# The gate matrix in memory: from token chunks to expert groups

## The chip, the cores and the metric

The kernel runs on one core of one Trainium2 chip. The metric is the device time of the whole kernel in microseconds (us). The kernel before was timed three times: a median of 2418.63 us, from 2416.98 to 2431.54.

## The reference, cut to what matters

The program is one inference step of a hybrid decoder layer for 512 prompt tokens and 64 sample tokens, with a width of 1024. First come two sequence mixers (mLSTM and RWKV-7) and their output product. Then comes the part that this case is about, a PEER mixer with 16384 experts. Each token picks 16 experts in each of 8 heads and gets a softmax gate for each pick:

```
idx = i1 * N_KEYS + i2
gate = jax.nn.softmax(cv, axis=-1)
act = gelu(einsum('bhkd,bd->bhk', u_emb[idx], xb))
out = einsum('bhk,bhkd->bd', gate * act, v_emb[idx])
```

For the prompt's first 448 tokens the kernel does not gather experts. It computes the dot products of all 16384 experts with all 448 tokens, takes the GELU of each, multiplies by a gate matrix (16384 experts by 448 tokens, zero nearly everywhere) and sums over the experts with dense products. The last 128 tokens (64 prompt tokens and the 64 sample tokens) gather their own rows of `peer_u` and `peer_v`.

## The kernel before, in words

There is no scheduler: each engine's program is written out by hand, runs in order, and waits on semaphores. The PEER part has two stages.

**The dots stage.** The experts come in 64 groups of 256. For group g, SP loads `u_raw` (1 MB, two buffers), ScalarE copies it to `u_hi` (L852), VectorE subtracts to get `u_lo` (L1949), and TensorE does 24 matmuls for each half of the group (`dots`, L1404). ScalarE takes the GELU of each half into `actb` (L860), and its DMA queue stores it to `act_scratch` (`store_acts`, L865). Beside this TensorE builds the gate matrix four tokens at a time (`gate_quad`, L1413, a "quad") from one-hot tiles that VectorE makes: `hot_b` (L2003) and `hot_e` (L2006) for two quads at once, `hot_a` (L2010) for each quad. ScalarE copies each quad from PSUM into `gst` (`copy_quad`, L881). A token tile of 128 tokens has 32 quads over 16 groups, so two quads a group; the last tile of 64 tokens has four quads a group. After each eight quads, so 32 tokens, one half of `gst` is full, with 128 x 32 values (16 KB) in each of 128 partitions. ScalarE then issues its store, 2 MB (L886), and there are 14 of these. The instruction that follows a gate store in ScalarE's program is always the activation store of that group (L865), and then come the copy to `u_hi` for the group after next and the next GELU. In a tile the gate stores stand behind the groups at positions 3, 7, 11 and 15; VectorE's program then works on what the code calls j = 4, 8, 12 of that tile, or j = 0 of the next. GpSimd gathers rows for the last 128 tokens all along, and VectorE reduces them (L1955, `sample_dot`).

**The sums stage.** The experts come in 32 groups of 512. For each one SP issues three loads (`load_group`): the activations `wts` (896 KB, L446), the gate values `gring` (896 KB, L447) and the rows of `peer_v` (2 MB, L448), into two buffers. VectorE multiplies `wts` by `gring` (L2188) and splits, ScalarE splits the other halves (L919, L921), and TensorE does 96 matmuls a group (L1462). Before the first group SP waits for all stores of activations and gates (L442, L443).

The gate matrix in memory, `gate_scratch`, is laid out by token chunk c: 14 blocks of 128 partitions x 128 expert columns x 32 tokens. A store fills one block, which is contiguous. A load of group g reads, for each partition, 4 expert columns x 32 tokens (512 bytes) from each of the 14 blocks, that is 14 x 128 = 1792 pieces of 512 bytes.

Of the kernel before, what the change touches and what calls it, by code (L numbers as in the profile page):

```python
# [31 lines left out]
GE = 4  # L32
EG = NE // 128 // GE
# [13 lines left out]
GC = 32  # L47
NCH = DS // GC
# [13 lines left out]
def hybrid_step(nc, xT_d, x_d, par_d, small_d, conv0_d, shift0_d, cn0_d, s0_d, w_in, w2_d, a2_d, g2_d,  # L62
                w_out, gffn_d, gfin_d, w_q, sub_d, pu, pu_rows, pv,
                y_o, cn_p_o, m_o, conv_o, s_p_o, shift_o, cn_s_o, s_s_o):
    f32 = mybir.dt.float32
# [8 lines left out]
    with ctx:  # L74
        def sb(name, shape, dt=f32, scope=ctx):
            return scope.enter_context(nc.sbuf_tensor(name, shape, dt))

        def sem(name):
            return ctx.enter_context(nc.semaphore(name))
# [157 lines left out]
        gst = sb("gst", [128, 2, 128, GC], scope=first)  # L237
# [37 lines left out]
        pe_sc.close()  # L275
        x1_d = nc.dram_tensor("residual_scratch", [NT, D], f32, kind="Internal").ap()
        act_d = nc.dram_tensor("act_scratch", [EG, 128, GE * DS], f32, kind="Internal").ap()
        gate_d = nc.dram_tensor("gate_scratch", [NCH, 128, 128, GC], f32, kind="Internal").ap()

        def pcol(name, t):  # L280
            return par[:, PCOL[name] + t:PCOL[name] + t + 1]
# [10 lines left out]
        s_gst = [sem("gates_stored0"), sem("gates_stored1")]  # L292
# [11 lines left out]
        def S(name):  # L304

            if name not in held:
                held[name] = sem(name)
            return held[name]
# [48 lines left out]
        def _(sp):  # L357
# [90 lines left out]
                sp.dma_start(v_raw[:, q, :].rearrange("p (e d) -> p e d", e=GE), v_src).then_inc(s_v[q], 16)  # L448

            pv_g = pv.rearrange("(g e p) d -> g p e d", e=GE, p=128)  # L450
            gate_v = gate_d.rearrange("c p (g e) t -> g p c (e t)", e=GE)
            for q in range(2):
                load_group(q, pv_g[q], act_d[q], gate_v[q])
            with sp.Fori(0, EG // 2 - 1) as i:
                for q in range(2):
# [4 lines left out]
                    g = bass.ds(i * 2 + (2 + q), 1)  # L460
# [113 lines left out]
        def _(act):  # L574
# [179 lines left out]
            for p in range(4):  # L754
                step, rest = beside(p, prep, post)
                y = XP[p % 2]["y"]
                for tiles in GROUPS:
                    n = TILES[tiles[0]][1]
# [114 lines left out]
            def copy_quad(quad):  # L873

                k, c = quad % 16, quad // 8
                o = 4 * (k % 8)
                if k % 8 == 0:

                    act.wait_ge(s_gst[c % 2], 16 * (c // 2 + 1))
                act.wait_ge(S("gmat_done"), quad + 1)  # L880
                act.activation(gst[:, c % 2, :, o:o + 4].rearrange("p a t -> p t a"),  # L881
                               bank[5 + k % 2][:, :].rearrange("p (t a) -> p t a", t=4), ACT.Copy
                               ).then_inc(S("gmat_copied"), 1)
                if k % 8 == 7:
                    act.wait_ge(S("gmat_copied"), 2 + quad + 1)
                    act.dma_start(gate_d[c], gst[:, c % 2, :, :]).then_inc(s_gst[c % 2], 16)  # L886

            split_u(0)
            for g in range(HEAD0):
# [8 lines left out]
            for g in range(HEAD0, UG):  # L898
                if g + 1 < UG:
                    split_u(g + 1)  # L900
                for e in range(GU):
                    gelu_tile(g, e)
                    if g < G0[4]:
                        copy_quad(2 * (g - HEAD0) + e)
                    else:
                        for r in range(2):
                            copy_quad(96 + 4 * (g - G0[4]) + 2 * e + r)
                store_acts(g)
                if g - 8 in G0[1:4]:
                    pos = G0[1:4].index(g - 8) + 2  # L910
                    shift_exp(pos, ORDER[pos])
# [1377 lines left out]
```

## Time and profile before

| what | value |
|---|---|
| median of three runs | 2418.63 us |
| time of the profiled execution | 2413.2 us |
| its span, first to last instruction | 2411.1 us |
| TensorE busy | 2197.0 us (91%) |
| VectorE busy | 1531.7 us (64%) |
| ScalarE busy | 719.1 us (30%) |
| mean granted TensorE clock | 0.929 |
| dots stage on TensorE | about 990 to 1713 us |
| hand-over to the sums stage | about 1713 to 1757.5 us |
| sums stage on TensorE | 1757.5 to 2382.7 us |

The profile is one execution; its time is 5.4 us under the median of the runs shown. The chain of waits names the work whose end set the end of the kernel; a stretch in which it is TensorE alone can only get longer by a new wait. The time of a DMA issue is how long the issuing engine's queue was held by it; from issue to landing is told apart from it. Queue q10 carries what ScalarE issues, q1 what SP issues and q0 GpSimd's gathers.

### The profile page before, as it was taken

How to read it: one execution, taken by the hardware profiler on the slowest of the kernel's cores; microseconds unless marked ns; L12 is line 12 of the kernel's file. 1: busy time of each engine (PE TensorE's matmuls, PEld its weight loads, DVE VectorE, ACT ScalarE, POOL GpSimd, SP SyncE). 2: the span in 40 equal slices, each digit the busy share in tenths (PEclk: the TensorE clock that was granted, in tenths of full speed). 3: DMA queues.
4: the chain of work that ended last, by engine and by line, in shares of the span. 5: the costliest groups of instructions: out<-in, count | busy, mean ns of one | idle time of the engine just before them, and what ended most of it. 6: DMA issues, size and time to landing. Idle time of an engine off the chain costs nothing.

```text
span 2411.1 us, 34896 instructions
## 1 busy us (share of the span) xinstructions
PE 2197.0 (91%) x14115; PEld 1800.9 (75%) x14115; DVE 1531.7 (64%) x2738; ACT 719.1 (30%) x875; POOL 394.3 (16%) x346
## 2 busy tenths in 40 slices
PE   5999997777679999899999999999489999999995
PEld 2545565665565477788988989988379999999995
DVE  1113355564652278897888888888477676666674
ACT  1212233232220200233454454454222222222221
POOL 3000000000000000003222222223133333333330
PEclk8999997686688999999999999999789999999998
DMA  5111110000201311246787787787788888888872
GB/s 174 64 42 43 48 38 4 2 7 1 76 7 45 135 36 70 93 172 243 260 302 281 261 303 282 259 301 280 286 307 301 308 311 309 312 313 314 313 255 96
DMA packets 164275, 437.33 MB, mean 181 GB/s; under 512 B 11968, under 2 KB 77248, under 8 KB 153792
## 3 DMA queue, kind: packets, MB, share of 16 engines
q1 hardware_dynamic: 116064, 242.81, 28.9%
q0 software_dynamic: 36864, 134.23, 15.3%
q10 hardware_dynamic: 11232, 58.73, 5.9%
q8 instruction: 75, 1.23, 0.2%
q14 instruction: 40, 0.33, 0.0%
HBM read 368.57 MB, written 67.17 MB: 181 GB/s over the span
## 4 chain that ended last, share of the span: by engine, by line
PE 78%; DVE 15%; issue 2%; ACT 2%; DMA 2%; POOL 0%; DVEq 0%; ACTq 0%; SPq 0%
PE bank L1462 26%; PE bank L1404 24%; PE bank L966 9%; PE bank L1413 3%; PE bank L1331 3%; PE bank L967 2%; PE bank L963 1%; DVE sc L1942 1%; DVE si L1941 1%; DVE si L1944 1%; DVE sv L1940 1%; PE bank L1037 1%; DVE sv L1943 1%; DMA act_scratch<-actb 1%; PE bank L1164 1%
## 5 line engine op out<-in xcount | busy, mean ns | idle before, releaser
L1462 PE MATMUL bank<-w_hi,v_hi 128*128 128x448 f32 x1024 | 375.1, 366 | 44.0 <-DVE w_lo L2195 44.0
L1404 PE MATMUL bank<-xhi,u_hi 128*128 128x448 f32 x1024 | 386.7, 378 | 9.1 <-DVE u_lo L1949 8.5
L1404 PE MATMUL bank<-xhi,u_lo 128*128 128x448 f32 x1024 | 376.0, 367 | 0.0
L1404 PE MATMUL bank<-xlo,u_hi 128*128 128x448 f32 x1024 | 375.1, 366 | 0.0
L1462 PE MATMUL bank<-w_lo,v_hi 128*128 128x448 f32 x1024 | 374.8, 366 | 0.0
L1462 PE MATMUL bank<-w_hi,v_lo 128*128 128x448 f32 x1024 | 374.8, 366 | 0.0
L561 POOL DMA_INDIRECT sca<-in_pu_rows,pick x128 | 177.7, 1388 | 739.1 <-DVE sdot L1955 448.3
L2201 DVE TENSOR_TENSOR v_lo<-wring,v_hi 128x4096 fp32r<-128x4096 f32 x32 | 141.6, 4425 | 205.9 <-ACT v_hi L919 205.9
L561 POOL DMA_INDIRECT rows_v<-in_pv,pick x128 | 194.3, 1518 | 463.7 <-DVE xs L2177 388.5
L919 ACT ACTIVATE v_hi<-wring 128x4096 fp32r<-128x4096 f32 x32 | 116.0, 3626 | 458.5 <-PE bank L1462 431.4
L1462 PEld LDWEIGHTS bank<-w_hi,v_hi 128*128 128x128 f32 x1024 | 193.0, 188 | 59.5 <-issue 44.2
L966 PE MATMUL bank<-xnT,wbuf 128*128 128x512 f32 x416 | 229.2, 633 | 0.0
L1404 PEld LDWEIGHTS bank<-xhi,u_hi 128*128 128x128 f32 x1024 | 193.2, 189 | 24.1 <-issue 8.1
L1404 PEld LDWEIGHTS bank<-xhi,u_lo 128*128 128x128 f32 x1024 | 193.8, 189 | 17.6
L1404 PEld LDWEIGHTS bank<-xlo,u_hi 128*128 128x128 f32 x1024 | 193.7, 189 | 15.3
L1462 PEld LDWEIGHTS bank<-w_lo,v_hi 128*128 128x128 f32 x1024 | 193.0, 189 | 15.3
L1462 PEld LDWEIGHTS bank<-w_hi,v_lo 128*128 128x128 f32 x1024 | 192.9, 188 | 15.3
L1949 DVE TENSOR_TENSOR u_lo<-u_raw,u_hi 128x2048 fp32r<-128x2048 f32 x64 | 146.6, 2291 | 73.8 <-ACT u_hi L852 73.5
L860 ACT ACTIVATE actb<-bank 128x448 f32<-128x448 f32 x128 | 69.9, 546 | 356.6 <-PE bank L1404 356.6
L2177 DVE SCALAR_TENSOR_TENSOR xs<-rows_v,sdot,xs 128x1024 f32<-128x1024 f32 x127 | 162.9, 1282 | 10.5 <-DMA rows_v<-in_pv,pick 3.3
L1955 DVE CUSTOM_DVE_ANT_0 sca<-sca,xs 128x1024 f32<-128x1024 f32 x128 | 151.7, 1220 | 7.3 <-DMA sca<-in_pu_rows,pick 7.3
L967 PEld LDWEIGHTS bank<-xnT,wbuf 128*128 128x128 f32 x416 | 80.1, 192 | 101.9 <-issue 101.9
(483 smaller groups left out, 3249.3 us busy)
## 6 DMA issues: line engine op xcount, KB each, us to landing
u_raw<-in_pu SPq DMA_DIRECT2D x64, 1024.0 KB, 4.9
wring<-in_pv SPq DMA_DIRECT2D x32, 2048.0 KB, 16.9
act_scratch<-actb ACTq DMA_DIRECT2D x64, 448.0 KB, 5.8
gate_scratch<-gst ACTq DMA_DIRECT2D x14, 2048.0 KB, 6.7
wts<-act_scratch SPq DMA_DIRECT2D x32, 896.0 KB, 4.7
gring<-gate_scratch SPq DMA_DIRECT2D x32, 896.0 KB, 8.6
wbuf<-in_w_in SPq DMA_DIRECT2D x4, 2048.0 KB, 10.1
wring<-in_w_q SPq DMA_DIRECT2D x4, 2048.0 KB, 8.7
```

The costliest lines, as they stand in the source:

```text
L561: pool.indirect_dma_start(dst, None, rows[:, :], bass.IndirectOffsetOnAxis(pick[:, s:s + 1], 0)).then_inc(s_row[s % RING], 16)
L919: act.activation(v_hi[:, q, :], v_raw[:, q, :], ACT.Copy).then_inc(S("v_hi_ready"), 1)
L966: mm(bank[b][0:w, :], wp[:, kt, c0:c0 + w], xnT[:, kt, 0:SEQ], start=kt == 0, stop=kt == KD - 1)
L967: ins = mm(bank[b + 1][0:w, 0:SAMP], wp[:, kt, c0:c0 + w], xnT[:, kt, SEQ:NT], start=kt == 0, stop=kt == KD - 1)
L1331: return mm(bank[jj % 6][0:n, :], mixT[:, kt, t0:t0 + n], w_o[:, half, kt, :], start=kt == 0, stop=kt == KD - 1)
L1404: ins = mm(bank[b][:, 0:DS], lhsT, rhs[:, 0:DS], **on)
L1413: ins = mm(bank[5 + k % 2][:, 128 * j:128 * j + 128], hot_b[:, 2 * (k % 4) + j // 2, :, j % 2], hot_a[:, k % 2, j // 2, part, :, j % 2], s ...
L1462: ins = mm(bank[c][:, 0:DS], lhsT, rhs[:, q, e, :], **on)
L1949: TT(u_lo[:, g % 2, :, :], u_raw[:, g % 2, :, :], u_hi[:, g % 2, :, :].bitcast(f32), ALU.subtract).then_inc(S(f"u_lo_ready{g % 2}"), 1)
L1955: dve.tensor_tensor_reduce(rows_u[s % RING], rows_u[s % RING], xs[:, :], 1.0, 0.0, ALU.mult, ALU.add, sdot[:, s:s + 1]).then_inc(S("row_us ...
L2177: STT(out=accS[:, :], in0=rows_v[:, s % RING, :], scalar=sdot[:, s:s + 1], in1=accS[:, :], op0=ALU.mult, op1=ALU.add).then_inc(S("row_adde ...
L2201: TT(v_lo[:, q, :], v_raw[:, q, :], v_hi[:, q, :].bitcast(f32), ALU.subtract).then_inc(S("v_lo_ready"), 1)
```

## The change

The scratch tensor gets another order of its axes: group, partition, token chunk, and then the 4 expert columns x 32 tokens of the chunk. The load of a group reads 7168 bytes in a row for each of the 128 partitions. The store of a chunk writes, for each of 128 partitions, 32 pieces of 512 bytes, one for each group; in a partition they stand 128 x 7168 bytes (896 KB) apart. So each of the 14 stores has 4096 pieces. No instruction is added, removed or moved, and bytes, buffers and semaphores are the same.

```diff
-        gate_d = nc.dram_tensor("gate_scratch", [NCH, 128, 128, GC], f32, kind="Internal").ap()
+        gate_d = nc.dram_tensor("gate_scratch", [EG, 128, NCH, GE * GC], f32, kind="Internal").ap()
...
-            gate_v = gate_d.rearrange("c p (g e) t -> g p c (e t)", e=GE)
+            gate_v = gate_d
...
-                    act.dma_start(gate_d[c], gst[:, c % 2, :, :]).then_inc(s_gst[c % 2], 16)
+                    act.dma_start(gate_d[:, :, c, :].rearrange("g p n -> p g n"),
+                                  gst[:, c % 2, :, :].rearrange("p (g e) t -> p g (e t)", e=GE)).then_inc(s_gst[c % 2], 16)
```

## Rows read from the trace of the kernel before

**Rows 1.** Chain of waits in order of time: start us, us, what.
```profile
1208.09 4.94 PE bank L1404 x24
...
1715.18 14.59 DMA act_scratch<-actb
...
1730.78 12.32 DMA wring<-in_pv
...
1757.54 625.11 PE bank L1462 x3072
```
**Rows 2.** SP in order of time, 1729 to 1743: start us, duration us, issue.
```profile
1730.31 0.43 SPq L447 DMA_DIRECT2D gring<-gate_scratch  x1
...
1736.00 6.15 SPq L448 DMA_DIRECT2D wring<-in_pv  x1
```
**Rows 3.** DMA packets in 1734:1736 and in 1740:1741 us.
```profile
DMA packets 1154, 0.59 MB, mean 295 GB/s; under 512 B 3, under 2 KB 1154, under 8 KB 1154
...
DMA packets 102, 0.42 MB, mean 418 GB/s; under 512 B 0, under 2 KB 0, under 8 KB 102
```
**Rows 4.** Queue q10 in 1254.5:1255.5 and 1300.6:1301.6 us: packets, MB, share of 16 engines.
```profile
q10 hardware_dynamic: 5, 0.08, 19.1%
...
q10 hardware_dynamic: 10, 0.16, 38.2%
```
**Rows 5.** ScalarE in order of time, around four of the gate stores.
```profile
1254.47 0.34 ACTq L886 DMA_DIRECT2D gate_scratch<-gst  x1
1254.85 0.66 ACTq L865 DMA_DIRECT2D act_scratch<-actb  x1
...
1300.00 1.82 ACTq L865 DMA_DIRECT2D act_scratch<-actb  x1
...
1662.51 1.92 ACT L852 ACTIVATE u_hi<-u_raw 128x2048 fp32r<-128x2048 f32 x1 [0.96 <-ACT gst L881]
...
1690.09 1.92 ACT L852 ACTIVATE u_hi<-u_raw 128x2048 fp32r<-128x2048 f32 x1 [0.95 <-ACT gst L881]
```
**Rows 6.** VectorE behind gate stores; in brackets its idle time before and who ended it.
```profile
1174.73 1.83 DVE L2010 TENSOR_TENSOR hot_a<-hot_e,hk_g 128x1536 bf16<-128x1536 bf16 x2
...
1257.55 2.29 DVE L1949 TENSOR_TENSOR u_lo<-u_raw,u_hi 128x2048 fp32r<-128x2048 f32 x1 [2.67 <-ACT u_hi L852]
...
1267.83 1.83 DVE L2010 TENSOR_TENSOR hot_a<-hot_e,hk_g 128x1536 bf16<-128x1536 bf16 x2
...
1303.88 2.29 DVE L1949 TENSOR_TENSOR u_lo<-u_raw,u_hi 128x2048 fp32r<-128x2048 f32 x1 [0.16 <-ACT u_hi L852]
...
1313.12 1.83 DVE L2010 TENSOR_TENSOR hot_a<-hot_e,hk_g 128x1536 bf16<-128x1536 bf16 x2
...
1666.41 2.29 DVE L1949 TENSOR_TENSOR u_lo<-u_raw,u_hi 128x2048 fp32r<-128x2048 f32 x1
...
1692.25 2.29 DVE L1949 TENSOR_TENSOR u_lo<-u_raw,u_hi 128x2048 fp32r<-128x2048 f32 x1
...
1696.92 0.96 DVE L2010 TENSOR_TENSOR hot_a<-hot_e,hk_g 128x1536 bf16<-128x1536 bf16 x1
```
**Rows 7.** TensorE's quads that need these one-hots, in order of time.
```profile
1178.99 0.86 PE L1413 MATMUL bank<-hot_a,hot_b 128*128 128x128 bf16 x12
...
1269.34 0.86 PE L1413 MATMUL bank<-hot_a,hot_b 128*128 128x128 bf16 x12
...
1314.81 0.86 PE L1413 MATMUL bank<-hot_a,hot_b 128*128 128x128 bf16 x12
...
1699.05 1.77 PE L1413 MATMUL bank<-hot_a,hot_b 128*128 128x128 bf16 x24
```
**Rows 8.** TensorE after its idle time at 1116 us, and the chain there.
```profile
1115.98 0.47 PE L1404 MATMUL bank<-xhi,u_hi 128*128 128x448 f32 x1 [3.63 <-DVE u_lo L1949]
...
1115.98 6.70 PE bank L1404 x24
```
**Rows 9.** Window 1118:1122 us; the last three numbers: granted clock, DMA share, GB/s.
```profile
1118.00:1122.00 4.00, 4.00 (x15) 3.61 (x14) 3.96 (x5) 0.00 (x0) 0.00 (x0) 0.65 0.86 354
```

## The prediction

> **What bounds the kernel now.** I read the chain of waits first. In the sums stage it is one piece, 625.11 us of TensorE without a break [rows 1]. The loads of that stage, which the change makes simpler, are therefore hidden already, with one exception: the hand-over before it. There the chain runs through the landing of the last activation store (14.59 us, issued right behind the last gate store) and then through the first load of `peer_v` (12.32 us), which stands behind the first gate load in SP's queue [rows 1]. In the dots stage the chain is TensorE too, in pieces like the 4.94 us for 24 matmuls [rows 1]. So the stage gets longer only if something new makes TensorE wait. The second view is how long a queue is held by a DMA issue, the third how many packets the DMA engines move in a microsecond, and the fourth the time between VectorE's one-hot tile and the quad that needs it.
>
> **The price of a 512-byte piece.** The first gate load ran alone for two microseconds: 1154 packets, nearly all of 512 bytes, so 577 a us over the 16 engines, 295 GB/s, while the 4 KB pieces behind it went at 418 GB/s [rows 3]. By the first rate the 4096 pieces of a store take 7.1 us; its 2 MB at 418 GB/s take 5.0. A load's 1792 pieces take 3.1 us, its 917 KB in long rows 2.2. This is a reading price; for a long run of 512-byte writes the trace has no row. I take the reading price, since it is the only row of this size. The ends are 418 GB/s (the piece costs nothing extra) and half as much again as the reading price.
>
> **Term 1, the load, -0.9 us.** Thirty of the 32 gate loads are hidden by the 625.11 us of TensorE, and would stay hidden if this cover shrank by a few us. The first stands ahead of the first `peer_v` load in the hand-over: 3.1 - 2.2 = 0.9 us less.
>
> **Term 2, the last store, +2.1 us.** In the hand-over everything waits for the last two stores: 7.1 - 5.0 = 2.1 us more.
>
> **Term 3, what stands behind the other 13 stores.** ScalarE's next instruction after a gate store is the activation store, on the same queue. How an issue is held shows on SP's side. The second `peer_v` load was held 6.15 us, from 1736.00 to 1742.15 [rows 2], although it is only an issue. Ahead of it in the queue stood, counted in descriptors per DMA engine with one each for the semaphore, 9 (activations), 113 (gates) and 33 (`peer_v`), and then 9 and 113 again: 277. At 1742.15 the first `peer_v` load was about 1 us from its landing at 1743.10 [rows 1], which at 102 packets a us [rows 3] is 6 per engine. So 155 - 6 = 149 were done and 128 were outstanding. My reading: a queue holds some 128 descriptors per engine, and the next issue is held until everything ahead of it has been put in. The gate load's 113 fit; its own issue took 0.43 us [rows 2]. The old gate store has 9 per engine and fits. The new one has 257 and does not: the activation store is held until 129 are done, which takes 129 x 16 / 577 = 3.6 us from the first piece on.
>
> When the first piece starts, the queue's packets show. At the store of 1254.47 five packets made 19.1% of the first microsecond, so it began 0.8 us in; at that of 1299.6, behind gathers in flight, ten made 38.2% of the second, so 1.6 us in [rows 4]. The activation store is issued 0.38 us after the gate store [rows 5]. It will be held 0.8 + 3.6 - 0.4 = 4.0 us where 0.66 stood, or 1.6 + 3.6 - 0.4 = 4.8 us where 1.82 stood [rows 5]. ScalarE loses 3.4 us a store, or 3.0.
>
> Who waits for ScalarE? Behind the store it makes `u_hi`, and VectorE stands waiting for it: idle 2.67 us at 1257.55, and 0.16 at 1303.88 [rows 6]. So `u_lo` and all of VectorE behind it move by the same time. What counts is the room between the next `hot_a` (one tile, 0.96 us) and its quad:
> - Group 11 of a tile, three stores: `hot_a` is done at 1268.79, its quad starts at 1269.34 [rows 6, 7]. Room 0.55; TensorE waits 3.4 - 0.55 = 2.8. Three times: **8.5 us**.
> - Group 15, two stores before a full tile: done at 1314.08, quad at 1314.81, room 0.7 [rows 6, 7]; 3.0 - 0.7 = 2.3 each: **4.5 us**.
> - Group 3, three stores: done at 1175.69, quad at 1178.99, room 3.3 [rows 6, 7]; 0.1 each: **0.3 us**. Group 7, three stores, has fewer operations on VectorE between; I cost it at nothing. Both lose their cover if the hold is over about 4 us.
> - The last tile, two stores, gathers in flight, so a hold of 4.8 against 0.66, 4.1 lost. At the first `u_hi` ends at 1664.43 and `u_lo` starts at 1666.41, room 2.0, and VectorE is busy from there on: 2.1 us. At the second the rooms are 0.24 (1692.01 to 1692.25) and 1.17 (1697.88 to 1699.05): 2.7 us [rows 5, 6, 7]. Together **4.8 us**.
>
> Term 3 is 18.1 us. SP's load of `u_raw` moves with `u_lo` but is needed a whole group later, two pieces of 4.94 us and two quads, so it stays covered. The later landing of the stores meets nothing before the hand-over: `gst` and `actb` have two buffers each.
>
> **Term 4, the clock.** [...] The new waits are seven of 2 to 3 us. Between nothing and 1.76 us each I take the middle, 0.9: **6.2 us**.
>
> **The sum**: -0.9 + 2.1 + 18.1 + 6.2 = 25.5 us on the profiled execution's 2413.2 gives 2438.7. The median of the runs is 5.4 above that execution, so I forecast 2444 us.
>
> **The rivals.**
> 1. *A 512-byte piece costs nothing extra as a write.* The store then runs at 418 GB/s, as the old one could. Half of it takes 129 x 16 x 512 bytes / 418 GB/s = 2.5 us, 1.1 less than above: seven waits shorter by 1.1 leave 10.1 us of term 3 (group 3 drops out), terms 2 and 4 go, the load still gives 0.9. 2413.2 + 9.2 + 5.4 = 2428 us, within 1%. [...] Against: 295 against 418 GB/s [rows 3]. Chance 0.16. [...]
> 2. *The issue is not held (the other side: not slower).* The place is the activation store behind each gate store; if ScalarE's queue takes 257 descriptors per engine at once, terms 3 and 4 go, and 2413.2 + 1.2 + 5.4 = 2420 us is left. [...] For it: I saw the limit on SP's queue only. Against: even the old nine descriptors held ScalarE's next issue for 0.66 to 1.82 us [rows 5], so it does wait for what is ahead. Chance 0.10.
> 3. *A long run of short writes is dearer*, half as much again: 129 pieces take 5.4 us. The hold grows by 1.8, the rooms of groups 3 and 7 are gone: 18.1 + 7 x 1.8 + 6 x 1.7 = 41 us, thirteen stops with up to 1.76 of clock, 23, and 5 at the hand-over: 2413.2 + 69 + 5.4 = 2487 us. For it: writes 896 KB apart, in 16 engines at once, for which there is no row. Chance 0.15.
> 4. *Faster by over 1%.* 24 us would have to come out of a hand-over whose first gate load is 3.1 us long. Chance 0.03.
>
> The forecast has what is left, 0.56; its own range is 2433 to 2460, mostly from the clock term (0 to 12 us) and the start of the pieces.
>
> **The numbers.** The range is 2425 to 2485: it takes in the forecast, rival 1 and the cheaper part of rival 3. A measurement of this kernel can tell about 1%, 24 us, from no change. Slower by over 1% (above 2443): 0.36 of the forecast's 0.56 and all of rival 3, 0.51. Faster 0.03. Within 1%: 0.46.
>
> **What would show it.** In the trace of the changed kernel: L865 behind L886 held about 4 us, elsewhere still 0.34; TensorE waiting for `hot_a` or `hot_e` some 2 to 3 us behind the stores of groups 11 and 15, and not behind those of groups 3 and 7; some 577 packets a us on q10; the landing of the gate store up by about 2 us; 1757.54 to the end unchanged in length. If L865 is held as before, term 3 is wrong from its root. If it is held but TensorE does not wait, I have the rooms wrong. If it is held 6 us or more, the price of the writes was too low.

## The result: 2448 us against 2418, and where the profile has it

Over four runs each the changed kernel took 2447.99 us and the kernel before 2417.81 us (medians; ratio 1.013, 95% interval 1.0068 to 1.0193). A second set of runs, four against nine on another chip, gave 2456.34 against 2417.93 (1.0185, 1.0146 to 1.0224). The change makes the kernel slower by 1 to 2%, so by 30 to 38 us. The forecast was 2444.

The page of the profile after, whose span answers to the 2411.1 us before. Line numbers from L887 on are one higher than before.

```profile
span 2443.8 us, 34866 instructions
PE 2199.6 (90%) x14115; PEld 1803.7 (74%) x14115; DVE 1530.4 (63%) x2738; ACT 715.4 (29%) x875; POOL 393.5 (16%) x346
...
PE 70%; DVE 19%; ACT 3%; issue 3%; ACTq 3%; DMA 2%; POOL 0%; DVEq 0%; SPq 0%
```

No engine has more to do than before, and the span is 32.7 us longer. TensorE's share of the chain fell from 78% to 70%, and what came in is VectorE (15 to 19%) and ScalarE's queue (none to 3%).

The prediction counts descriptors per DMA engine. The traces count packets, and divided by the 16 engines they bear the counts out. ScalarE's queue q10 has 11232 packets before, for 64 activation stores and 14 gate stores, so 144 each or 9 per engine; after it has 66784, which is 64 x 144 + 14 x 4112, so 257 per engine for a gate store. On SP's queue the loads of the first two groups, 1730.3 to 1757 us before, are 4960 packets, 310 per engine, which is 2 x (9 + 113 + 33). Of these 96 are under 512 bytes, 16 for each of the six loads; that they are the semaphore's is my reading.

ScalarE in order of time, around the first gate stores of the trace after (start, duration in us; in brackets the idle time before); these answer to [rows 5]:

```profile
1246.17 0.39 ACTq L886 DMA_DIRECT2D gate_scratch<-gst  x1
1246.60 5.33 ACTq L865 DMA_DIRECT2D act_scratch<-actb  x1
1252.03 1.92 ACT L852 ACTIVATE u_hi<-u_raw 128x2048 fp32r<-128x2048 f32 x1 [5.89 <-issue]
...
1297.10 0.39 ACTq L886 DMA_DIRECT2D gate_scratch<-gst  x1
1297.53 6.80 ACTq L865 DMA_DIRECT2D act_scratch<-actb  x1
```

The gate store itself is issued in 0.39 us. The activation store behind it, a DMA of 128 plain rows, holds ScalarE for 5.33 and 6.80 us where it had 0.66 and 1.82. The thirteen holds ahead of the hand-over are 4.84 to 6.80 us, 5.4 on the mean. The fourteenth, in the hand-over, is 10.91 us (0.56 before), but there the chain runs through the landing of the stores and not through ScalarE. The same places on VectorE and TensorE, in order of time, answer to [rows 6, 7]:

```profile
1253.98 2.29 DVE L1950 TENSOR_TENSOR u_lo<-u_raw,u_hi 128x2048 fp32r<-128x2048 f32 x1 [7.41 <-ACT u_hi L852]
1264.25 1.83 DVE L2011 TENSOR_TENSOR hot_a<-hot_e,hk_g 128x1536 bf16<-128x1536 bf16 x2
...
1265.27 0.86 PE L1414 MATMUL bank<-hot_a,hot_b 128*128 128x128 bf16 x12 [3.71 <-DVE hot_a L2011]
```

VectorE stands 7.41 us waiting for `u_hi`, where it had stood 2.67, so it is 4.7 us late from there on; TensorE's quad waits 3.71 us for its one-hot. Over the stage from 1150 to 1760 us, TensorE's waits by who ended them (us in total, times, longest), after; before, `hot_a` had 1.0 us in one wait and `u_lo` none:

```profile
PE bank L1414 <- DVE hot_a L2011: 29.6, 15, 4.4
PE bank L1405 <- DVE u_lo L1950: 2.3, 4, 1.3
```

And behind such a wait the clock. The chain of waits, and the busy time of 1266 to 1270 us (third number from the end: granted clock), which answer to [rows 8, 9]:

```profile
1266.13 6.49 PE bank L1405 x24
```

```profile
1266.00:1270.00 4.00, 4.00 (x15) 3.57 (x13) 4.00 (x5) 1.12 (x1) 0.30 (x1) 0.57 0.13 20
```

Those 24 matmuls took 6.49 us where they take 4.94, and the granted clock of the first 4 us was 0.57.

The hand-over, by the chain of waits after [rows 1]:

```profile
1748.68 15.08 DMA act_scratch<-actb
...
1764.76 10.87 DMA wring<-in_pv
...
1790.07 625.32 PE bank L1463 x3072
```

**The account.** It is made by the places of the fourteen gate stores, which both traces have:

| stretch | before, us | after, us | difference |
|---|---|---|---|
| start to first gate store | 1164.1 | 1154.0 | -10.1 |
| first to last gate store | 550.7 | 594.3 | +43.6 |
| last gate store to first matmul of the sums | 42.7 | 41.8 | -0.9 |
| sums stage | 625.1 | 625.3 | +0.2 |
| end | 28.4 | 28.4 | 0 |

By position in a tile, the interval that follows a gate store grew by 0.5 to 1.3 us behind groups 3 and 7 (from 45.2), by 5.8 to 6.0 behind group 11, by 5.9 and 3.5 behind group 15 (from 45.5), and by 4.9 and 6.1 in the last tile. Of the 43.6 us, 31 are TensorE's added waits; the other 12.6 is TensorE being slow behind them. Its busy time between the two marks rose from 548.3 to 560.9 us for the same 3556 matmuls, and the mean granted clock there fell from 1.00 to 0.98.

The 10.1 us ahead of the first gate store come from no part of the change. In the fourteen traces of this study the first gate store was issued anywhere from 1154.0 to 1171.0 us; the second trace of the kernel before has it at 1168.4 and that of the changed kernel at 1165.7. So the first trace of the changed kernel was a lucky one, and the loss that belongs to the change is some 42 us, as the second set of runs (38 us) has it more nearly than the first (30).

### The profile page after: what moved, and what is told of

Its sections match the earlier page's. It is cut to its first block, busy times and chain, and to the rows that moved or that the text cites. A ratio compares the mean times of both kernels' runs of the same rounds, so it can differ in the third digit from the quotient of the medians.

```text
span 2443.8 us, 34866 instructions
## 1 busy us (share of the span) xinstructions
PE 2199.6 (90%) x14115; PEld 1803.7 (74%) x14115; DVE 1530.4 (63%) x2738; ACT 715.4 (29%) x875; POOL 393.5 (16%) x346
## 3 DMA queue, kind: packets, MB, share of 16 engines
q10 hardware_dynamic: 66784, 58.73, 7.0%
## 4 chain that ended last, share of the span: by engine, by line
PE 70%; DVE 19%; ACT 3%; issue 3%; ACTq 3%; DMA 2%; POOL 0%; DVEq 0%; SPq 0%
PE bank L1463 26%; PE bank L1405 17%; PE bank L967 8%; PE bank L1332 3%; PE bank L1414 3%; ACTq L865 2%; DVE sca L1956 1%; PE bank L968 1%; PE bank L964 1%; DVE sc L1943 1%; DVE si L1942 1%; DVE si L1945 1%; ACT u_hi L852 1%; DVE isel L2087 1%; DVE sv L1941 1%
## 5 line engine op out<-in xcount | busy, mean ns | idle before, releaser
L1405 PE MATMUL bank<-xhi,u_hi 128*128 128x448 f32 x1024 | 389.7, 381 | 11.7 <-DVE u_lo L1950 11.6
L1463 PEld LDWEIGHTS bank<-w_hi,v_hi 128*128 128x128 f32 x1024 | 193.0, 188 | 58.7 <-issue 43.3
L1463 PEld LDWEIGHTS bank<-w_lo,v_hi 128*128 128x128 f32 x1024 | 193.0, 188 | 15.3
```

The costliest lines, as they stand in the source:

```text
L1405: ins = mm(bank[b][:, 0:DS], lhsT, rhs[:, 0:DS], **on)
L1463: ins = mm(bank[c][:, 0:DS], lhsT, rhs[:, q, e, :], **on)
```

## The experiments

My theory going in: the activation store behind the gate store is held until the DMA engines have worked off part of the 4096 pieces, ScalarE is late by that, VectorE with it, and TensorE waits. The rival: the short pieces cost by their presence in the DMA engines and in memory (contention), whoever issues next.

### Taking away what stands behind the gate store

On the changed kernel, `copy_quad` no longer issues the store; `store_gates` holds the same lines and is called behind `store_acts`:

```diff
-                if k % 8 == 7:
-                    act.wait_ge(S("gmat_copied"), 2 + quad + 1)
-                    act.dma_start(gate_d[:, :, c, :].rearrange("g p n -> p g n"),
...
+            def store_gates(quad):
+                c = quad // 8
+                act.wait_ge(S("gmat_copied"), 2 + quad + 1)
+                act.dma_start(gate_d[:, :, c, :].rearrange("g p n -> p g n"),
...
                 store_acts(g)
+                if last_quad % 8 == 7:
+                    store_gates(last_quad)
```

> The changed kernel with one edit: behind the groups that fill a gate chunk ScalarE issues the activation store first and the gate store after it, so that its next DMA issue comes a group (11 us) later. Hold theory: the activation store is held some 0.34 us again, the 43 us that the dots stage had gained between the first and the last gate store go, and the kernel takes 2418 us less up to 1 us from the load, so a ratio of 0.997 to 1.002 to the kernel before. In the trace the intervals between gate stores are 45.2 us again. Rival, contention: the scattered pieces cost by sitting in the DMA engines beside the other transfers, whoever issues next; then the pieces are the same, the intervals stay near 51 us behind groups 11 and 15, and the time stays near 2448 us (1.013).

Measured: 2418.19 us, ratio 1.0005 (0.9974 to 1.0036). ScalarE in order of time:

```profile
1260.16 0.34 ACTq L865 DMA_DIRECT2D act_scratch<-actb  x1
1261.32 0.39 ACTq L888 DMA_DIRECT2D gate_scratch<-gst  x1
1261.81 1.92 ACT L852 ACTIVATE u_hi<-u_raw 128x2048 fp32r<-128x2048 f32 x1 [0.52 <-ACT gst L881]
```

The 4096 pieces are stored as before, and `u_hi` starts 0.5 us after the gate store's issue. From first to last gate store it is 550.7 us, to the tenth what the kernel before has. The whole loss was what stood behind the store in its own queue. In the dots stage contention is out: the same pieces beside the same gathers and loads cost nothing.

### The halves of the change alone

The load alone: the kernel before with its old store, where the load takes runs of 7 KB in memory for each partition (so the wrong values, at the new layout's addresses):

```diff
-            gate_v = gate_d.rearrange("c p (g e) t -> g p c (e t)", e=GE)
+            gate_v = gate_d.rearrange("c p n t -> (c p n t)").rearrange("(g p n) -> g p n", g=EG, p=128).rearrange("g p (c n) -> g p c n", c=NCH)
```

> The kernel before with the load alone changed: the gate store writes its contiguous block as before, the load reads 7168 bytes in a row for each partition, from wherever they stand, so the gate values are not the right ones. It shows what the load alone is worth. Hold theory: nothing in the dots stage changes, the first gate load in the hand-over takes 2.2 us instead of 3.1, the time is 1 us less, ratio 0.999 to 1.000. Rival, DMA pressure: if the 1792 short pieces a group had cost the sums stage something, the 625 us piece would get shorter too. I expect it not to.

Measured: 2417.53 us, ratio 0.9997 (0.9967 to 1.0026); from the last gate store to the first matmul of the sums 41.9 us, where the two traces of the kernel before have 42.7 and 43.1. The load is worth about 1 us in the hand-over and nothing in the dots stage. The sums stage of this trace took 637.4 us, at the upper of two levels that the last section describes, so it can't show a gain there; in the changed kernel's own traces there is none (625.3 and 624.3 us, against 625.1 and 624.9).

The store alone: the changed kernel, with the load reading 512-byte pieces at the old addresses (again the wrong values):

```diff
-            gate_v = gate_d
+            gate_v = gate_d.rearrange("g p c n -> (g p c n)").rearrange("(c p g n) -> c p g n", c=NCH, p=128, g=EG).rearrange("c p g n -> g p c n")
```

> The changed kernel with the load as before: the store writes 4096 pieces of 512 bytes, the load reads 14 pieces of 512 bytes for each partition, 2 MB apart, so the gate values are not the right ones. Hold theory: all of the loss is in the store, so 2449 us, ratio 1.012 to 1.015, one us over the changed kernel. If the load had its part in the loss, this run lies clearly under 2448.

Measured: 2468.08 us, ratio 1.021 (1.0151 to 1.0268). I had expected 2449. By the trace the two parts that belong to it are as expected: 594.0 us from first to last gate store (+43.3) and 44.2 in the hand-over, 1.5 over the kernel before. That is 45 us; the rest of the 48 is inside the interval. So by the two stretches that the change lengthens or shortens, all of the loss is in the store. My expectation was low in part because it was drawn from the first, lucky runs. The changed kernel's second set (2456 us) is still 12 us under this run, whose trace has the sums stage at the upper level, 636.9 us and so 11.6 over the changed kernel's. Nothing here shows that its load or its store has a part in that.

### The same lateness without any DMA changed

On the kernel before, ten short copies on ScalarE behind each activation store that follows a gate store:

```diff
+                if last_quad % 8 == 7:
+                    for _ in range(10):
+                        link(act.activation(gap0[:, 0:DS], xhi[:, 0, :].bitcast(f32), ACT.Copy))
```

> The kernel before, stores and loads untouched, with ten short copies on ScalarE (128x448 each, into a tile that nobody reads) behind each activation store that follows a gate store. It puts some 4.5 to 5 us of ScalarE's time where the hold stands in the changed kernel, with no DMA changed. If ScalarE being late is all there is to it, the thirteen delays cost about what the holds cost: intervals between gate stores of 50 to 51 us behind groups 11 and 15, about 46 behind 3 and 7, and 30 to 40 us in all (ratio 1.012 to 1.017). Rival, contention: with the old stores in the DMA engines there is little loss, under 10 us.

Measured: 2480.19 us, ratio 1.0261 (1.0206 to 1.0316), 610.9 us from first to last gate store, +60.2. The copies had cost more than I took for them, 6.07 us and not 4.5 to 5:

```profile
1204.42 0.47 ACTq L865 DMA_DIRECT2D act_scratch<-actb  x1
1204.93 6.07 ACT L912 ACTIVATE gap<-xhi 128x448 f32<-128x448 f32 x10 [0.93 <-ACT gst L881]
```

(The whole time holds a sums stage at the upper level too, 637.5 us.) So the comparison with the changed kernel was not a fair one, and I made it again with `range(8)`.

> The kernel before with eight ScalarE copies behind each activation store that follows a gate store; ten of them took 6.07 us, so eight take 4.86. The thirteen holds of the changed kernel average 5.4 us where the kernel before has 0.6, so ScalarE is as late here as there, with no DMA changed. If ScalarE's lateness is all of it, the time from the first to the last gate store is 41 to 45 us over the 550.7 of the kernel before (the changed kernel: 43.5 and 41.7), and shorter behind groups 3 and 7 than the 2 to 3 us that ten copies cost. Rival, part of the loss is contention: 30 us or less.

Measured: 594.8 us from first to last gate store, +44.1. The time was 2470.09 in its one run, with a sums stage of 636.4 us, 11.3 over that of the kernel before. The trace:

```profile
1258.34 0.64 ACTq L865 DMA_DIRECT2D act_scratch<-actb  x1
1259.03 4.85 ACT L912 ACTIVATE gap<-xhi 128x448 f32<-128x448 f32 x8 [1.10 <-issue]
```

TensorE's waits for `hot_a` in the same stage:

```profile
PE bank L1417 <- DVE hot_a L2014: 28.4, 15, 3.7
```

With 4.85 us of ScalarE's time in the place of the hold and the old stores in the DMA engines, the loss is the changed kernel's (+43.6 and, in its second trace, +41.7), and so are TensorE's waits: 28.4 us in 15, against 29.6 in 15. Place by place the two differ by up to 3 us. Together with the first experiment this shows the cause from both sides: ScalarE's lateness suffices, and without it nothing is left.

### How long the hold is, by the pieces

Pieces of 1 KB, two expert groups side by side (the loads take their 512-byte half of each piece):

```diff
-        gate_d = nc.dram_tensor("gate_scratch", [EG, 128, NCH, GE * GC], f32, kind="Internal").ap()
+        gate_d = nc.dram_tensor("gate_scratch", [EG // 2, 128, NCH, 2 * GE * GC], f32, kind="Internal").ap()
...
-                                  gst[:, c % 2, :, :].rearrange("p (g e) t -> p g (e t)", e=GE)).then_inc(s_gst[c % 2], 16)
+                                  gst[:, c % 2, :, :].rearrange("p (g e) t -> p g (e t)", e=2 * GE)).then_inc(s_gst[c % 2], 16)
```

> The changed layout with 1 KB pieces: two expert groups stand side by side, so a store has 2048 pieces, 129 descriptors per DMA engine, and a load reads 14 pieces of 512 bytes 1 KB apart. Theory of the prediction, 128 descriptors fit a queue: the activation store is hardly held (under 1.5 us), the gate-store intervals are 45.2 us all through. Rival, that some 60 to 80 fit, as the changed kernel's trace has it, where 180 to 200 of 257 were done at the release: it is held until 50 to 70 of the 1 KB pieces are done, 2.5 to 3.5 us, and the intervals behind groups 11 and 15 are 1.5 to 2.5 us longer, those behind 3 and 7 not; 8 to 16 us between the first and last store.

Measured: 2438.54 us in its one run (with the sums stage at 637.7). Of the thirteen holds ahead of the hand-over nine are 1.50 to 2.76 us, and the four at the places where the changed kernel's are longest, beside more gathers, are 3.38 to 4.24; 564.1 us from first to last gate store (+13.4), with intervals of 46.5 to 46.8 behind group 11 and 45.2 behind 3 and 7. For example:

```profile
1254.97 0.39 ACTq L886 DMA_DIRECT2D gate_scratch<-gst  x1
1255.40 2.38 ACTq L865 DMA_DIRECT2D act_scratch<-actb  x1
```

The prediction's limit of 128 falls: 129 descriptors per engine should have been held for next to nothing. The rival's 60 to 80 fares little better, since the hold is shorter than it says.

Half of the pieces at 512 bytes ahead of the activation store, half behind it, each by this with `i` 0 and 1:

```diff
+            def store_half(c, i):
+                gs = slice(EG // 2 * i, EG // 2 * (i + 1))
+                act.dma_start(gate_d[gs, :, c, :].rearrange("g p n -> p g n"),
+                              gst[:, c % 2, 64 * i:64 * i + 64, :].rearrange("p (g e) t -> p g (e t)", e=GE)).then_inc(s_gst[c % 2], 16)
```

> The changed kernel with each gate store cut in two DMAs of 2048 pieces of 512 bytes: the first half of the groups ahead of the activation store, the second half behind it. The activation store now has 129 descriptors per engine ahead of it, as with the 1 KB pieces, but half the bytes. If the hold is a time per piece made (some 1 ns each, whatever the size), it is 1.5 to 2.4 us as there. If it is the time until all but some 100 pieces per engine have been moved, it is about 1.3 us, since 512-byte pieces go at 680 a us and 1 KB ones at some 395. The gate-store intervals behind group 11 are up to 1 us longer than 45.2, all others as before; 2 to 6 us in all.

Measured: 2431.38 us in its one run (sums stage 637.4). The activation store is held 1.0 to 2.0 us in most places, 3.0 to 3.6 beside gathers, and the second half-store behind it is held too, which I had not counted:

```profile
1244.80 0.39 ACTq L875 DMA_DIRECT2D gate_scratch<-gst  x1
1245.23 1.65 ACTq L865 DMA_DIRECT2D act_scratch<-actb  x1
1246.91 1.20 ACTq L875 DMA_DIRECT2D gate_scratch<-gst  x1
```

So ScalarE still loses some 2 to 3 us a store, and first to last is 565.9 us, +15.2 where I had expected 2 to 6. Cutting a store in two does not take the whole loss away if ScalarE issues all of it in one place. The holds lie between my two readings, and they are shorter than the 1.5 to 2.8 us behind 1 KB pieces, with the same 129 descriptors ahead and half the bytes: the number of pieces alone does not set the hold. (The 1 KB pieces went at 377 a us by their trace, 754 packets in 1257:1259 us, and not at the 395 of the expectation.)

With pieces of 2 KB (the loads take 7168 bytes in a row wherever they stand, so the wrong values):

```diff
-        gate_d = nc.dram_tensor("gate_scratch", [EG, 128, NCH, GE * GC], f32, kind="Internal").ap()
+        gate_d = nc.dram_tensor("gate_scratch", [EG // 4, 128, NCH, 4 * GE * GC], f32, kind="Internal").ap()
...
-                                  gst[:, c % 2, :, :].rearrange("p (g e) t -> p g (e t)", e=GE)).then_inc(s_gst[c % 2], 16)
+                                  gst[:, c % 2, :, :].rearrange("p (g e) t -> p g (e t)", e=4 * GE)).then_inc(s_gst[c % 2], 16)
```

> The changed layout with pieces of 2 KB: 1024 pieces a store, 65 descriptors per DMA engine; the load reads 7168 bytes in a row a partition wherever they stand, so the gate values are not the right ones. Both readings of the hold put it near the kernel before: under 1.5 us (by the piece), or 0.6 (65 fit any of the limits seen). The intervals are 45.2 us and the time from the first to the last gate store is 551 to 553 us.

Measured: holds of 0.59 to 0.88 us but for one of 2.23, intervals as in the kernel before, 550.7 us from first to last; 2413.47 in its one run, with the sums stage at the lower level, 624.8. 65 descriptors per engine cost nothing here.

**What the limit is stays open.** The packets of q10 give these runs 2064 for a gate store of 1 KB pieces and for each half-store, so 129 per engine, and 1040 with 2 KB pieces, so 65. I counted the pieces that had been moved when the activation store was let go, in the traces of the changed kernel and of the 1 KB pieces, for the first twelve gate stores of each. Of 257 descriptors per engine 179 to 223 had gone, so 34 to 78 were left; of 129, 21 to 64 had gone, so 65 to 108 were left. Ahead of the prediction SP's queue had let its next issue go with 128 left. Two issues between those of [rows 2] spoke against a limit of 128 already. The first `peer_v` load had 122 descriptors per engine ahead of it by the prediction's count and should not have been held; it was, for 1.95 us:

```profile
1730.78 1.95 SPq L448 DMA_DIRECT2D wring<-in_pv  x1
1732.77 2.71 SPq L446 DMA_DIRECT2D wts<-act_scratch  x1
```

No one number fits. The time from the gate store's issue to the release is the plainer reading: about 1.0 us for 9 descriptors per engine and for 65 (but for one place each, 2.2 and 2.7), 1.9 to 3.2 for 129 (1.4 to 2.5 with 512-byte pieces), 5.3 to 5.9 for 257. For 129 and 257 it is longer by up to 2 us in the four places beside more gathers. The fourteenth store does not fit this reading: in the hand-over, beside the most gathers of all, the release took 11.3 us behind 257 and 7.8 behind 129. Whether a limit on what is outstanding sets the hold, a time per descriptor or both, these runs do not show.

### A version that beats both

The hold is a matter of order, so the change can be had without it, with the gate store behind the activation store as in the first experiment. What is left of the hand-over is then mostly the wait for the last stores and the 2 MB load of `peer_v` behind it. That load needs no store, so it can go ahead of the wait, if VectorE waits for the stores itself before `v_lo` is written over their buffers. On SP's queue, and on VectorE's:

```diff
             sp.wait_ge(S("dots_done"), 2 * GU + GU * UG)
+            pv_g = pv.rearrange("(g e p) d -> g p e d", e=GE, p=128)
+            sp.dma_start(v_raw[:, 0, :].rearrange("p (e d) -> p e d", e=GE), pv_g[0]).then_inc(s_v[0], 16)
...
+            for q in range(2):
+                dve.wait_ge(s_act[q], 16 * (UG // 2 + 1))
+                dve.wait_ge(s_gst[q], 16 * (NCH // 2 + 1))
             split_v(0)
```

> The changed layout with the gate store issued behind the activation store, and the first load of peer_v issued as soon as the dots are done, ahead of the wait for the last stores; VectorE waits for the stores itself before it writes over their buffers. In the hand-over the chain was store landing 15, peer_v load 11 to 12, five splits and products 14 us. With peer_v and its first split ahead, what follows the stores is the two small loads (5 to 6 us) and then product, w_hi and w_lo (6 us): 12 us less if the last gate store lands when it did, 8 to 10 if the 2 MB of peer_v beside it hold it up by 2 to 4 us. So 2406 to 2412 us, ratio 0.995 to 0.997. Rival: the 4 KB pieces of peer_v take turns one for one with the 512-byte pieces, the gate store lands 6 us or more later, and the gain is under 5 us.

Measured: 2402.74 us, ratio 0.9939 (0.9901 to 0.9977). The chain of its hand-over:

```profile
1720.23 19.12 DMA gate_scratch<-gst
...
1739.82 6.96 DMA gring<-gate_scratch
```

The hand-over is 32.9 us, some 10 less than before, as expected; the whole time fell by 15 us and so by more than I had expected, but whole times differ by that much by chance (last section). The last gate store lands after 19.12 us where it had 15.55 in the run with the order alone, which eats 3.6 us of the gain, within what I had allowed. The pieces take turns with the 4 KB pieces of the load, nearly one for one whatever their size: in 1727:1729 us of this trace the gathers' queue moved 97 packets, SP's 98 (0.34 MB) and ScalarE's 93 (0.10 MB), in 1729:1731 it was 107, 101 (0.41 MB) and 108 (0.06 MB), where ScalarE's alone moved 1360 in 1735:1737.

Both orders, so the store behind the activation store and the early load, on the old layout:

> The layout of the kernel before, with the gate store behind the activation store and the first load of peer_v ahead of the wait for the last stores: the version with both edits but without the change. In the run with the new layout the last gate store landed after 19.1 us, 4.5 us later than before, since 512-byte pieces take turns with pieces of 4 KB, and the hand-over from the last gate store to the first matmul was 32.9 us (before: 42.7). With 16 KB pieces the store should land after 15 to 16 us and the short pieces of the gate load cost 1 us, so a hand-over of 30 to 31 us, the kernel 12 us under the kernel before: 2405 us, ratio 0.993 to 0.996. If it is 0.994 or more, the change is worth nothing here even with its hold taken away.

Measured: 2407.44 us, ratio 0.9965 (0.9943 to 0.9986), hand-over 32.0 us:

```profile
1712.21 15.89 DMA gate_scratch<-gst
...
1728.57 9.32 DMA gring<-gate_scratch
```

The store lands 3.2 us sooner than with short pieces, the gate load takes 2.4 us longer, and the hand-over is 0.9 us shorter. The ratio is above the 0.994 from which on I had called the change worth nothing even with its hold taken away. The two intervals overlap, so the timings don't rank the layouts. Both intervals lie under 1, so both versions beat both kernels; what gains is the early load, 9 to 11 us of hand-over in either layout, and the layout moves the hand-over by about a microsecond.

The two kernels again, beside these:

> The kernel before, unchanged, for a trace on the chip of this set of runs. In the four traces of the first set TensorE took 637 us for the 3072 matmuls of the sums stage where the kernel before had 625 in its own trace, and the first gate store came at anything from 1154 to 1171 us. If both are the chip's and the execution's, this trace shows the same 637 us or so, and an early part within those 17 us; if they come from the changes, it shows 625 and 1164. The interval from the first to the last gate store should be 550.7 us again.

> The changed kernel once more, beside the others. Its trace had 43.5 us more between the first and the last gate store, 0.9 us less in the hand-over and 10 us less before the first store, which no part of the change touches. If those 10 us are chance, this run is 40 to 44 us over the kernel before (ratio 1.016 to 1.018); if they belong to the change, it is 30 to 33 (1.013).

Measured: the kernel before took 2417.72 us in the profiled run and has its first gate store at 1168.4 us, 550.7 us to the last one, and 624.9 us in the sums. The changed kernel has 1165.7, then 592.4 (+41.7), a hand-over of 42.1 against 43.1, and 624.3; its ratio of 1.0185 is just above the upper of the two ranges that I had laid out. The early 10 us were chance.

## Why the prediction was right, and where its steps missed

**The sign and the place.** The forecast rested on one thing that the diff does not show: a DMA issue waits for what stands ahead of it in its queue, and the gate store has ScalarE's next issue right behind it. That held, with the order of the places: large behind groups 11 and 15 and in the last tile, small behind 3 and 7, though not nothing there, as forecast. The sums stage did not change (625.1 to 625.3), as its unbroken chain had said.

**Terms 1 and 2, the hand-over: +1.2 forecast, -0.9 and -1.0 measured.** The load alone made the hand-over 0.8 to 1.2 us shorter, near the 0.9. In the chain it gave more: the wait for `peer_v` behind it is 10.8 to 11.0 us in four traces with 7 KB runs in the load, and 12.3 to 13.1 in five with the old one. The landing of the last activation store before it eats part of that, and it differs by itself: 14.2 to 15.3 us in five traces with the old store, 15.1 to 15.7 in three with the new one. So the agreement with 0.9 is in part luck. The last store was over-priced: in the chain its successor landed 0.5 us later (15.08 against 14.59) and not 2.1, and that is inside this spread. Gathers were in flight beside it in both kernels (1.9 MB in those 15 us); that they hide most of the short pieces' price is argued, not shown. With the old load the hand-over was 1.5 us longer.

**The price of a piece.** Taken at 577 a us from a reading row. As writes they go faster; DMA packets of the trace after in 1248:1250 us:

```profile
DMA packets 1360, 0.70 MB, mean 348 GB/s; under 512 B 0, under 2 KB 1360, under 8 KB 1360
```

That is 680 a us, 348 GB/s, still under the 418 of 4 KB pieces, so rival 1's premise was half right: 512-byte pieces came to 418 GB/s neither as reads (295 [rows 3]) nor as writes.

**Term 3, the step that failed in its size: 18.1 us forecast, 30.9 measured.** The failing part is "a queue holds some 128 descriptors per engine", which I had from one SP issue of 6.15 us. It made the hold 4.0 us, or 4.8 beside gathers; measured are 4.8 to 5.4, and 5.7 to 6.8. The piece price, too dear, hid part of the error: at 680 a us the same limit would have given 3.4 us. With holds of 5.4 us the rooms do the rest: behind group 11, 5.3 - 0.66 - 0.55 = 4.1 us in place of 2.8 (measured 3.7), and behind groups 3 and 7 the cover is used up, as the prediction had said of a hold over 4 us (waits of 0.9 to 1.0 us and 0.3 to 0.4). By place, TensorE's idle time grew by 11.8 us behind group 11 (forecast 8.5), 7.1 behind group 15 (4.5; it waited for `u_lo` there too, 1.3 us at 1308.80, which the prediction did not count), 2.9 behind group 3 (0.3), 1.1 behind group 7 (0) and 8.1 in the last tile (4.8). Rival 3, dearer writes, gave the right kind of enlargement by a reason that the runs refute.

**Term 4: 6.2 us forecast, 12.6 measured.** TensorE was slower behind its waits, as the term has it (6.49 us for 24 matmuls, the granted clock of the first 4 us at 0.57). With waits of up to 4.4 us and not 2 to 3, most places came near or over the upper end, 1.76 us each, rather than the middle (the kernel before took 6.70 us for 24 matmuls in place of 4.94 behind a wait of 3.63 us, the granted clock of 1118:1122 at 0.65 [rows 1, 8, 9]): 1.9 to 2.0 us behind group 11, 1.9 and 0.4 behind group 15, 1.7 and 1.2 in the last tile, and 1.5 in all behind groups 3 and 7.

**The sum.** Of 25.5 us forecast, the parts that belong to the change made 42.7 in the first trace and 40.7 in the second. The first timing (2448) came close to 2444 in part because the early 10 us happened to fall the right way; the second (2456) is 12 us over. Both lie in the range, and the chance of "slower by over 1%", 0.51, left out the case that came: the count of descriptors that a queue takes was doubted upwards only, in rival 2, and a longer hold was laid to the price of a piece alone.

**Rival 2**, the issue is not held, is refuted by every trace with 129 or more descriptors ahead. Its other half, that without the hold the change is worth about a microsecond, is what the marks of the first experiment show: 550.7 us from first to last gate store and a hand-over of 42.0 us, against 42.7 and 43.1.

**Where the hold is booked.** In the trace after, the gate store's issue of 4096 pieces carries 0.39 us, and the activation store behind it 4.84 to 6.80 us in the thirteen places ahead of the hand-over. So the place to look at is the next DMA of the same queue.

## What to carry to other kernels

Count the pieces of a DMA per DMA engine, and look at what the same engine issues next: 65 per engine cost nothing here (but for one of 14 places), 129 cost 1 to 2 us and 257 some 5 us of the issuing engine's own time, more beside many gathers, booked under the following DMA. If such a transfer can't be avoided, issue it last before a stretch in which that engine has no other DMA, or from a queue whose engine computes nothing (the second was not tried here). And when a layout trades long stores for long loads, ask first which of the two is on the path: here all but one load was hidden, and each of the thirteen stores ahead of the hand-over made TensorE wait.

## What the runs showed that I had not expected

- The sums stage, 3072 matmuls without a break at a granted clock of 1.00 behind the first 25 us, takes either 624.3 to 625.3 us (five traces) or 636.4 to 637.7 us (nine traces), so 203.5 or 207.5 ns a matmul, and nothing between. Both occur on one chip in one set of runs, with the same granted clock and no waits, so a stretch of TensorE alone can differ by 12 us without a new wait. The change has no part in it: the kernel before and the changed kernel are at the lower level in both of their traces, while the run with the load alone is at the upper and that with 2 KB pieces at the lower. The two programs traced twice kept their level, so whether it goes with the program or with the execution is not separated. What sets it is open.
- The part ahead of the first gate store, in which all these programs are the same, differs by up to 17 us between executions. In the first pair of traces the granted clock of 210 to 315 us was 0.93 before and 1.00 after. A difference of one whole time to another is thus worth little here under some 15 us; a stretch between two marks is the better measure: for the kernel before, first to last gate store agreed to 0.1 us in two traces and the hand-over to 0.4, for the changed kernel to 1.9 and 0.3.
